# Two-layer hybrid decoder trunk: score/value order in the attention, 128-row convolution, split rotation tables and reordered projections

### What does this kernel compute?

```python
for l in range(2):                     # h: (2048, 1024) on one core, layers in order
    n = modulate(rmsnorm(h)); h += 0.5*gate * swiglu(n)          # 1024 -> 2*2816 -> 1024
    n = modulate(rmsnorm(h)); z = n @ mix_w_in[l]                # q, k, v, gates, u, v, ga, gb
    # sparse attention, 8 heads of 64 in 2 key groups, three branches:
    #  o_cmp: 127 compressed keys; compress(t, j) = silu(einsum('nld,ldf->nf', blk + pe[j], w1[j])) @ w2[j]
    #         with blk = windows of 32 positions, 16 apart
    #  o_sel: causal attention to 16 chosen blocks of 64;  o_win: a window of 512
    y_a = sigmoid(zg)[0]*o_cmp + sigmoid(zg)[1]*o_sel + sigmoid(zg)[2]*o_win
    y_b = gelu(u) * (ws @ layernorm(gelu(v)) + bs)               # in chunks of 128 positions
    h += gate * ((sigmoid(ga)*(y_a@proj_a) + sigmoid(gb)*(y_b@proj_b)) @ w_out)
    n = modulate(rmsnorm(h)); h += 0.5*gate * swiglu(n)
return rmsnorm(h)
```

### What does the change do?

Scores are issued two steps ahead of the value products, ahead of those of the same turn; the exponentials rotate through three buffers instead of two. The selection's transposition moves one step earlier, and the last row's transposition moves into the merge. The modulation products of layer 1 are spread, 8 matmuls in every second step from step 16 on. The convolution of the compression takes two window positions on 128 rows and both groups in one matmul (16 instead of 64 per weight set), on a copy that DMAs shift by 16 positions. The rotation table comes in four parts, the first ahead of the last hold, and the projection units of the front stand in another order. The gates' sigmoid is made of an exponential, an addition and a reciprocal. The diff's core:

```diff
-        cmpT = av(24 * KB, 8 * KB, BF16).rearrange("p (j t) -> p j t", j=2)
-        w1v = av(40 * KB, 16 * KB, BF16).rearrange("p (j l f) -> p j l f", j=2, l=32)
+
+        CW = S + 16
+        cmpX = av(24 * KB, 8 * CW, BF16).rearrange("p (j g t) -> p j g t", j=2, g=2)
+        w1v = av(41 * KB, 8 * KB, BF16).rearrange("p (j l f) -> p j l f", j=2, l=16)
         rope = av(56 * KB, 16 * KB, F32).rearrange("p (a t) -> p a t", a=2)
...
-        pT = [hv((58 + 2 * i) * KB, 2 * KB) for i in range(2)]
+        pT = [hv((58 + 2 * i) * KB, 2 * KB) for i in range(2)] + [av(93 * KB, 2 * KB, BF16)]
...
-        MOD_ROW = 4
+        MOD0 = 16
+
+        def mod_row(n):
+
+            return STEPS[MOD0 + 2 * n][0] + 1
 
 
         FRONT = [("kc", tb, j) for tb in range(4) for j in range(2)]
         for n in range(4):
             FRONT += [("rope", n), ("V", n)]
-        FRONT += [("bt",), ("conv", 0), ("rope", 4), ("comp", 0), ("V", 4), ("conv", 1), ("rope", 5), ("comp", 1), ("V", 5), ("V", 6), ("V", 7)]
-        for n in range(6, 12):
-            FRONT += [("rope", n), ("u", n - 6)]
-        FRONT += [("u", 6), ("u", 7)]
+        FRONT += [("bt",), ("conv", 0), ("rope", 4), ("comp", 0), ("V", 4), ("conv", 1), ("rope", 5), ("comp", 1), ("V", 5)]
+        FRONT += [("rope", 6), ("V", 6), ("rope", 7), ("V", 7)] + [("rope", n) for n in range(8, 12)] + [("u", i) for i in range(8)]
+        fillers = [("V", i) for i in range(8, 12)] + [("u", i) for i in range(8, 16)] + [("V", 12), None, ("V", 13), None]
         for tq in range(16):
-            FRONT += [("v", tq), ("u", tq + 8) if tq < 8 else ("V", tq)]
+            FRONT += [("v", tq)] + ([fillers[tq]] if fillers[tq] else [])
             if tq >= 2:
                 FRONT += [("sp", tq - 2)]
-        FRONT += [("sp", 14), ("sp", 15)]
+        FRONT += [("V", 14), ("sp", 14), ("V", 15), ("sp", 15)]
         BANKS, turn = {}, 0
         for unit in FRONT:
-            n = {"rope": 2, "conv": 3, "comp": 2}.get(unit[0], 1)
+            n = {"rope": 2, "conv": 2}.get(unit[0], 1)
             BANKS[unit] = [(turn + i) % 6 for i in range(n)]
             turn += n
...
-                e.wait_ge(*fo_mm.after((l, 0, 14, 3, 7)))
-                for half in range(2):
-                    e.dma_start(out=w1v[half * 64:half * 64 + 64].rearrange("p j l f -> p (j l f)"),
-                                in_=w1_d[l]).then_inc(*d_cmpw.mark((l, half)))
+
+                e.wait_ge(*d_hout.after((l, 3)))
+                e.dma_start(out=w1v.rearrange("p j l f -> p (j l f)"), in_=w1_d[l]).then_inc(*d_cmpw.mark((l, 1)))
...
+                    if tb == 3:
+                        e.wait_ge(*fo_mm.after((l, 0, 14, 3, 7)))
+                        e.dma_start(out=rope[:, :, 0:512], in_=rope_d[:, :, 0:512]).then_inc(*d_rope[0].mark(l))
                     e.wait_ge(*h_ok.after(("ffn", l, 0, 14, 7, tb)))
                     e.dma_start(out=hold_d[tb].rearrange("p (c t) -> p c t", c=8),
...
-                e.wait_ge(*fo_mm.after((l, 0, 14, 3, 7)))
-                e.dma_start(out=rope, in_=rope_d).then_inc(*d_rope.mark(l))
+                for tb in range(1, 4):
+                    cols = slice(tb * 512, (tb + 1) * 512)
+                    e.dma_start(out=rope[:, :, cols], in_=rope_d[:, :, cols]).then_inc(*d_rope[tb].mark(l))
...
+                e.wait_ge(*cmp_cp.after((l, 3, 1)))
+                for j in range(2):
+                    e.dma_start(out=cmpX[64:128, j, 0, 16:S], in_=cmpX[0:64, j, 0, 32:CW]).then_inc(*d_sh.mark((l, j, 0)))
+                    e.dma_start(out=cmpX[0:64, j, 1, 16:S], in_=cmpX[64:128, j, 1, 0:S - 16]).then_inc(*d_sh.mark((l, j, 1)))
...
+            def mod_chunk(sv, j, fc):
+
+                for kc in range(8):
+                    m = e.matmul(PS(7, 0, 128, j, j + 1), lhsT=sv[:, kc, fc * 128:(fc + 1) * 128], rhs=scb[:, kc:kc + 1],
+                                 start=(kc == 0), stop=(kc == 7))
+                return m
+
+            def mod_part(s, fc):
+
+                key = ("mod", 1, s)
+                r = filled(key)
+                sv = slot_ap(r).rearrange("p (k f) -> p k f", k=8)
+                if fc == 0:
+                    e.wait_ge(*d_slot[r % 3].after(key))
+                    if s == 0:
+                        take(7)
+                m = mod_chunk(sv, s * 4 + fc, fc)
+                if fc == 3:
+                    m.then_inc(*mod_mm.mark((1, s)))
+                    last_use(key, mod_mm.after((1, s)))
+                    if s == 17:
+                        leave(7, mod_ok, (1, 2))
...
-                        for ll in range(32):
-                            m = e.matmul(PS(banks[0], 0, 128, 0, 1), lhsT=w1v[0:64, j, ll, :], rhs=peT[:, j, ll:ll + 1], start=(ll == 0), stop=(ll == 31))
+                            e.wait_ge(*d_sh.after((l, 1, 1)))
+                        for ll in range(16):
+                            m = e.matmul(PS(banks[0], 0, 128, 0, 1), lhsT=w1v[:, j, ll, :], rhs=peT[:, j, ll:ll + 1], start=(ll == 0), stop=(ll == 15))
                         m.then_inc(*conv_mm.mark((l, "pe", j)))
                         leave(banks[0], pe_ok, (l, j))
                         take(banks[1])
-                        take(banks[2])
-                        for ll in range(32):
+                        for ll in range(16):
+                            m = e.matmul(PS(banks[1], 0, 128, 0, 2 * NCMP), lhsT=w1v[:, j, ll, :],
+                                         rhs=cmpX[:, j, :, 16 + ll:16 + ll + 16 * (NCMP - 1) + 1:16], start=(ll == 0), stop=(ll == 15))
+                        m.then_inc(*conv_mm.mark((l, "h", j)))
+                        leave(banks[1], hc_ok, (l, j))
...
-                cmp_qk(0)
                 for b in range(4):
                     take(b)
+                cmp_qk(0)
                 scores(0)
-                cmp_pv(0)
+                scores(1)
                 for i, (r, place, tiles) in enumerate(STEPS):
                     n = NROW[r]
-                    if i < LAST:
-                        scores(i + 1)
+                    if i + 2 <= LAST:
+                        scores(i + 2)
+                    if i == 0:
+                        cmp_pv(0)
                     if place == 0 and r < 31:
                         cmp_qk(r + 1)
                     values_of(i)
                     if r > 0 and place == min(1, n - 1):
-                        fin(r - 1)
+                        fin(l, r - 1)
                     if r < 31 and place == min(2, n - 1):
                         cmp_pv(r + 1)
-                    if r < 31 and ROWS[r + 1][1] >= FIRST_SEL and place == min(6, n - 2):
+                    if r < 31 and ROWS[r + 1][1] >= FIRST_SEL and place == min(5, n - 3):
                         sel_t(r + 1)
-                    if place == n - 1 and r >= MOD_ROW and steps:
-                        mod(*steps.pop(0))
-                fin(31)
...
+                            fin(l, 31)
...
-                        e.activation(out=cmpT[:, j, tb * 512:(tb + 1) * 512], in_=PS(banks[0]), func=AF.Copy).then_inc(*cmp_cp.mark((l, tb, j)))
...
-                e.activation(out=gates, in_=gates, func=AF.Sigmoid).then_inc(*ga_ok.mark(l))
+                e.activation(out=gates, in_=gates, func=AF.Exp, scale=-1.0).then_inc(*ga_ok.mark(l))
...
-                    if i >= 2:
-                        e.wait_ge(*pv_mm.after((l, i - 2)))
-                    e.activation(out=pT[i % 2][:, 0:n * 512], in_=psum[:, i % 2 * 1024:i % 2 * 1024 + n * 512], func=AF.Exp,
+                    if i >= 3:
+                        e.wait_ge(*pv_mm.after((l, i - 3)))
+                    e.activation(out=pT[i % 3][:, 0:n * 512], in_=psum[:, i % 2 * 1024:i % 2 * 1024 + n * 512], func=AF.Exp,
                                  scale=0.125).then_inc(*ex_ok.mark((l, i)))
...
+                step(e.tensor_scalar(out=gates, in0=gates, scalar1=1.0, scalar2=None, op0=ALU.add), ("ga", 0))
+                step(e.reciprocal(out=gates, in_=gates), ("ga", 1))
```

More of the change, by code:

```diff
@@ L66, in assemble @@
     mix_gab_d = dram("mix_gab", [2, 8, 128, 3072])
-    peT_d = dram("cmp_peT", [2, 64, 2, 32])
-    w1_d = dram("cmp_w1", [2, 64, 2 * 32 * 128])
+    peT_d = dram("cmp_peT", [2, 128, 2, 16])
+    w1_d = dram("cmp_w1", [2, 128, 2 * 16 * 128])
     w2e_d = dram("cmp_w2e", [2, 128, 192])
@@ L126, in assemble @@
         pebias = sb("pebias", [128, 2], F32)
-        peT = sb("peT", [64, 2, 32], BF16)
+        peT = sb("peT", [128, 2, 16], BF16)
         w2e = sb("w2e", [128, 192], BF16)
@@ L139, in assemble @@
         d_stg = [beat(f"d_stg{i}", 16) for i in range(2)]
-        d_cmpw, d_cmpc, d_rope, d_er = beat("d_cmpw", 16), beat("d_cmpc", 16), beat("d_rope", 16), beat("d_er", 16)
+        d_cmpw, d_cmpc, d_er = beat("d_cmpw", 16), beat("d_cmpc", 16), beat("d_er", 16)
+        d_sh, d_rope = beat("d_sh", 16), [beat(f"d_rope{i}", 16) for i in range(4)]
         d_hout, d_hin = beat("d_hout", 16), [beat(f"d_hin{i}", 16) for i in range(4)]
@@ L222, in assemble @@
```

(86 more changed lines are left out.)

16 lines of the change are left out of this document (6 added, 10 removed).

### What did one profiled run look like?

One profiled execution on the slowest core, in us unless ns is written; L12 is line 12 of the kernel. 1 busy time (PEld: TensorE's weight loads), 2 busy tenths in 40 slices (PEclk: granted clock), 3 DMA queues, 4 the chain that ended last, 5 costly groups with the idle time before them and its releaser, 6 DMA issues.

```text
span 3464.3 us, 52232 instructions; the slowest of 8 cores (3453.9 to 3464.3 us)
## 1 busy us (share of the span) xinstructions
PE 3162.1 (91%) x18596; PEld 1462.8 (42%) x18596; DVE 1352.4 (39%) x2656; ACT 1120.2 (32%) x1577; POOL 285.2 (8%) x329
## 2 busy tenths in 40 slices
PE   3899998887878999999999999989777799999998
PEld 1344443444433444444444444434333344444443
DVE  2232325464443343323253231536545333531315
ACT  3301015136774233010150101412676622501014
POOL 1000002031100000000010000122100000100001
PEclk8999999889999999999999999979899999999999
DMA  7535265224613213031311213241100222313012
GB/s 173 89 54 101 42 100 165 58 39 81 109 24 107 42 32 67 13 69 19 60 31 25 49 25 61 86 110 31 29 2 2 73 63 46 55 25 61 13 37 98
DMA packets 55960, 204.93 MB, mean 59 GB/s; under 512 B 7392, under 2 KB 13856, under 8 KB 41888
## 3 DMA queue, kind: packets, MB, share of 16 engines
q0 software_dynamic: 18624, 138.11, 22.6%
q1 hardware_dynamic: 37088, 63.48, 5.6%
HBM read 308.21 MB, written 25.17 MB: 96 GB/s over the span
## 4 chain that ended last, share of the span: by engine, by line
PE 79%; DVE 7%; ACT 4%; issue 4%; DMA 4%; SPq 1%; DVEq 1%; POOL 0%; ACTq 0%; POOLq 0%
PE ps L580 34%; PE ps L601 17%; PE ps L858 6%; PE ps L623 4%; PE ps L888 3%; ACT hT L1039 3%; PE ps L788 3%; PE ps L804 2%; PE ps L630 2%; DMA arena<-c_rope 2%; PE ps L872 2%; PE ps L865 2%; PE ps L557 1%; DVE arena L1296 1%; PE ps L691 1%
## 5 line engine op out<-in xcount | busy, mean ns | idle before, releaser
L580 PE MATMUL ps<-nT,arena 128*128 128x512 bf16 x5632 | 1226.5, 380 | 17.9 <-ACT nT L939 11.9
L580 PEld LDWEIGHTS ps<-nT,arena 128*128 128x128 bf16 x5632 | 550.7, 98 | 687.5 <-issue 32.5
L960 ACT ACTIVATE arena<-ps 128x512 f32<-128x512 f32 x352 | 209.2, 597 | 1336.9 <-PE ps L580 1333.2
L1131 DVE TENSOR_TENSOR arena<-arena,ps 128x512 bf16<-128x512 f32 x352 | 241.1, 687 | 961.2 <-PE ps L580 923.4
L601 PE MATMUL ps<-arena 128*128 128x512 bf16 x2816 | 611.7, 379 | 0.0
L1039 ACT ACTIVATE hT<-ps 128x1024 bf16<-128x1024 f32 (+1 forms) x424 | 413.9, 996 | 127.8 <-PE ps L788 79.9
L601 PEld LDWEIGHTS ps<-arena 128*128 128x128 bf16 x2816 | 275.3, 98 | 331.5
L1155 DVE SCALAR_TENSOR_TENSOR hT<-ps,der,hT 128x512 f32<-128x512 f32 x384 | 287.1, 749 | 282.9 <-PE ps L601 282.9
L788 PE MATMUL ps<-hT 128*128 128x512 bf16 x824 | 281.8, 402 | 10.9 <-DVE hT L1286 10.8
L804 PE MATMUL ps<-hT 128*128 128x65 bf16 x3296 | 176.5, 197 | 99.1 <-ACT hT L1039 56.8
L804 PEld LDWEIGHTS ps<-hT 128*128 128x128 bf16 x3296 | 139.5, 100 | 281.0 <-issue 270.5
(11 more groups left out here) (130 smaller groups left out, 2001.3 us busy)
## 6 DMA issues: line engine op xcount, KB each, us to landing
arena<-ffn_w_in POOLq DMA_DIRECT2D x44, 1024.0 KB, 8.7
arena<-ada_w POOLq DMA_DIRECT2D x36, 1024.0 KB, 10.3
arena<-ffn_w_out POOLq DMA_DIRECT2D x8, 2048.0 KB, 20.0
hold<-hT SPq DMA_DIRECT2D x8, 2048.0 KB, 7.5
hT<-hold SPq DMA_DIRECT2D x8, 2048.0 KB, 19.4
arena<-mix_gab POOLq DMA_DIRECT2D x16, 768.0 KB, 7.3
hT<-xT SPq DMA_DIRECT2D x4, 2048.0 KB, 28.3
outT<-hT SPq DMA_DIRECT2D x16, 512.0 KB, 2.8
```

Source lines behind the costliest of these rows:

```text
L580: m = e.matmul(PS(b + a), lhsT=sv[:, kc, a, cc * 128:(cc + 1) * 128], rhs=N_(kc, tb), start=(kc == 0), stop=(kc == 7))
L960: e.activation(out=sab[n % 3], in_=PS(2 * (n % 3)), func=AF.Silu).then_inc(*silu_ok.mark((l, i, c, tb)))
L1131: e.tensor_tensor(out=gbuf[:, c - c0, tb * 512:(tb + 1) * 512], in0=sab[n % 3], in1=PS(2 * (n % 3) + 1), op=ALU.mult).then_inc(*g_ok.mark(k))
```

### What were the times without the change?

| what | value |
|---|---|
| time, median of 3 runs | 3489.69 us (3468.68 to 3728.28) |
| profiled execution: its own time | 3465.9 us |
| profiled execution: span of the slowest core | 3464.3 us |
| TensorE matmul busy | 3162.1 us (91%) |
| VectorE busy | 1352.4 us (39%) |
| ScalarE busy | 1120.2 us (32%) |
| GpSimd busy | 285.2 us (8%) |
| chain that ended last: TensorE | 79% of the span |
| chain that ended last: VectorE, ScalarE, DMA | 7%, 4%, 4% |

### What was predicted before the run?

Attention was taken as bound by ScalarE's 229 us of busy time, about 280 us with gaps. Terms 55 + 50 + 40 = 145 us off the profiled 3465.9 us give 3321 us; with the median 24 us above, 3345 us, range 3280 to 3420 us.

### Faster or slower?

The edit cost 1.1% of the run time.

The changed kernel takes 3509.07 us (median of 8 runs, 3502.06 to 3919.86) against 3479.18 us for the kernel before in the same series; the ratio is 1.0109 with a 95% interval of 1.008 to 1.0138. It is slower by about 1.1%, where the forecast was 4% faster. Runs that were disturbed on one half of the chip are left out of the ratios but not out of the medians, so the kernels are compared by the ratios.

A forecast was written before the change was run, and what follows sets the result against it.

The forecast's parts named there:

- ScalarE should run nearly through: Attention of layer 1: with scores issued ahead and a third buffer, ScalarE hardly idles; about 280 us instead of 335.0 us.
- 55 and 50 us less in the two attentions: Attention of layer 1 shorter by 55 us, that of layer 0, which also has the modulation products, by 50 us.
- ScalarE's 229 us of work: Attention of layer 1: ScalarE's busy time, taken as the floor of the 335.0 us stretch.
- The strongest other way: Attentions: long rows already at ScalarE's pace, earlier transposition stalls TensorE; only 15 us each, about 3420 us; within 2% 0.13.
- 20 us less per layer in the front: Front of each layer: gains from the rotation table, the convolutions and the value weights, 20 us together.
- the value weights' wait: Front: the value weights' transfer, 8.27 us on the chain, should hide behind the u units; about 4 us.
- The table's wait: Front: the rotation table's transfer, 31.2 us on the chain, costs TensorE only 8.7 us of projections waiting for the rotation.
- The convolution's term: Front: each convolution of 7.53 us streams half its columns afterwards, some 3.8 us less, twice per layer.

### Why was the prediction wrong?

The kernel became 1.1% slower (ratio 1.0109, 1.008 to 1.0138); the forecast was 4% faster. **The main cause:** moving the scores two steps ahead pushed other work behind waits in queues that run in program order. The compressed-branch scores of the next row came to stand behind scores that can start only when the running exponential has freed their PSUM banks, so ScalarE idled at the compressed exponential (the one of the next row's compressed scores) in every row, 65.7 us in layer 1 against 27.5 us. And TensorE stood at the selection's transposition, one step earlier than before (35.4 us in layer 1 against 11.5 us). With the compressed scores alone put back in front the kernel took 3471.49 us instead of 3509.07 us (ratio 0.9983); with the transposition put back as well, 3434.57 us (0.9901). The two account for 2.1%, some 72 us.

- *"The next exponential is ready through such a wait, so ScalarE should run nearly through."* This is the step that failed. ScalarE's idle time ahead of the large exponentials of layer 1 was 66.6 us and is 64.6 us, and at the compressed exponential it more than doubled. The lead was counted in steps, as if it were free of the exponential; but with two pairs of score banks the scores two steps on wait for the same exponential as the value products before them. In layer 1 TensorE waited 25.1 us for exponentials ahead of value products; now it waits 36.5 us for them ahead of scores. So the lead changes which of the two comes first after that exponential, and what is listed behind the scores pays. I had seen what the value products wait for, and not asked what the compressed scores would now wait for.
- *55 and 50 us less in the two attentions.* They took 31 and 26 us more. Even with both orders put back the longer lead gave nothing: 3434.57 us against 3441.6 us with the whole loop of before (ratios 0.9901 and 0.9914, intervals overlapping). In layer 1 it takes 17.7 us out of TensorE's wait for the accumulators, and 14.2 us come back at the selection's transposition. The chain on VectorE ahead of it takes some 5 us from the compressed products on; that it now has to fit in fewer microseconds is the reading, not a measurement. For ScalarE the lead saves 11 us ahead of the large exponentials and costs 14 us at the compressed one. With the selection left out, the same lead is worth 43 us (3352.73 against 3396.2 us): in layer 1 it then saves 29 us ahead of the large exponentials and costs some 12 us at the compressed one. The mechanism behind the forecast exists, then, but the selection stood in its way long before ScalarE's 229 us of work.
- *The strongest other way: the earlier transposition stalls TensorE, at about 3420 us.* The mechanism was right and the size too small, and it was the lesser of two. With the transposition alone put back, nothing measurable came of it (ratio 1.0085 against 1.0109); with the compressed scores in front already, it was worth 28 us.
- *20 us less per layer in the front.* On core 3 it was 15.0 and 11.9 us, and over the eight cores 12 and 11 us in the median: right in kind, and a little over half in size. With only the attention's loop put back the kernel stood at 0.9914, 30 us below the one before, of which the fronts give some 20 us. Of the terms, the value weights' wait went as said: 4.2 us of TensorE, and none after. The table's wait went too, 5.7 us on core 3, but a new wait of 5.0 us for the rotation came some 70 us further on in the front, where four rotations now stand one behind another and wait for the copies of rotated queries, so on balance it gave almost nothing (5.7 and 5.4 us). The convolution's term, 3.8 us twice, was wrong: 7.53 us became 7.34 us. TensorE's waits for banks ahead of the convolution (4.2 us) and ahead of a value projection (2.0 us), which had no term, went away.

Why the convolution did not get shorter shows in the starts of its matmuls. Before, those of the two groups, each on its own 64 rows, start in pairs; after, there is one on 128 rows with the columns of both. The kernel before, up to two moments of its first convolution in layer 1 (start, us for all that are listed):

```profile
2287.47 0.39 PE L691 MATMUL ps<-arena 64*128 64x127 bf16 x2 [2.33 <-DVE hT L1189]
```
```profile
2287.47 0.62 PE L691 MATMUL ps<-arena 64*128 64x127 bf16 x4 [2.33 <-DVE hT L1189]
```

Two matmuls of 127 columns are over after 0.39 us and four after 0.62 us, so a pair takes 0.23 us; of the changed kernel's 16 matmuls of 254 columns in 7.34 us, one takes 0.46 us. Both are 1.81 ns for each column that streams, and 32 pairs of 127 columns are as many as 16 matmuls of 254. The forecast halved the columns of matmuls that already ran side by side.

Left open: why a column takes 1.81 ns there, where a projection's 512 adjacent columns take 0.216 us, 0.42 ns per column. The granted clock does not explain it, for it was 0.50 before and 0.84 after at the same pace. The page "SBUF — State Buffer" of the Trainium skill, section "Door 1: The DMA port swizzle", says that each access that crosses to a new line of 16 bytes pays a penalty. The convolution reads every 16th bf16 value, 32 bytes apart, before and after, which would fit; no run here changed the stride.

### What carries over to other kernels?

A software pipeline with a longer lead is only as long as its buffers allow: before counting a gain, write down for each moved instruction what it waits for, and look at everything that is listed behind it on an in-order engine. Where two waits lie one behind the other, undoing one of them can show nothing; test them singly and together. And find the chain with the longest latency through all engines (here the selection): a faster loop gives it less time, and it takes the gain back.

### What did the runs show of the hardware?

TensorE's granted clock in the attention of layer 1 changed with the order alone, the matmuls being the same: 0.93 before, 0.88 after, 0.85 with only the compressed scores put in front, 0.86 with only the transposition put back, 0.88 with both, 0.92 with the loop of before. It does not go by TensorE's idle time as a whole (83 us before, 101 us after, 82 us with the compressed scores in front). The four kernels at 0.85 to 0.88 are those in which TensorE waits 23 to 37 us at the transposition; in the two at 0.92 and 0.93 it waits 11 us there. That these waits set the clock is not shown.

In the changed kernel, two matmuls of 512 columns started 0.21 us apart, the pace of 2.4 GHz. After a 2.03 us wait at the transposition they came 0.41 to 0.42 us apart, the pace of 1.2 GHz, until about 863 us; after one of 1.89 us, 14 us later, they stayed at 0.21 to 0.22 us:
```profile
857.00 0.59 PE L817 MATMUL ps<-hT 128*128 128x512 bf16 x2
...
859.86 0.31 PE L803 MATMUL ps<-identb,selpen 128*96 128x128 bf16 x1 [2.03 <-DVE arena L1317]
...
861.49 0.62 PE L817 MATMUL ps<-hT 128*128 128x512 bf16 x1
861.90 0.63 PE L819 MATMUL ps<-mneg,identb 128*128 128x512 bf16 x1
...
874.93 0.38 PE L817 MATMUL ps<-hT 128*128 128x512 bf16 x1
875.15 0.38 PE L819 MATMUL ps<-mneg,identb 128*128 128x512 bf16 x1
```
So an added wait can cost more than its own length. ScalarE, when fed, starts a large exponential 0.90 to 1.00 us after the last one (865.95, 866.85, 867.85), although each shows some 1.02 us of busy time: neighbours overlap by a little.
